# A ninth ring slot, a dt projection with stationary weights, and another matmul order at the router of a hybrid decoder step

**Profiler page.** One profiled execution on the slowest core, in us unless ns is written; L12 is line 12 of the kernel. 1 busy time (PEld: TensorE's weight loads), 2 busy tenths in 40 slices (PEclk: granted clock), 3 DMA queues, 4 the chain that ended last, 5 costly groups with the idle time before them and its releaser, 6 DMA issues.

```text
span 1599.4 us, 16100 instructions
## 1 busy us (share of the span) xinstructions
PE 1473.8 (92%) x6705; PEld 673.8 (42%) x6705; DVE 387.5 (24%) x862; ACT 200.4 (13%) x385; POOL 131.4 (8%) x173
## 2 busy tenths in 40 slices
PE   6999999999999999899998888898789998998896
PEld 4775555554677764333332322322233332322332
DVE  4662425538441113411111101100010101001001
ACT  2223221120440002000000000000000000000002
POOL 0110303212003300000000000000000000000000
PEclk9999999999999999799999999999999999999998
DMA  6433222388944349699999999999999999999995
GB/s 212 147 105 106 73 107 89 126 283 313 331 156 135 106 144 430 272 420 427 428 427 428 426 428 428 427 427 427 426 430 426 428 428 427 427 427 427 427 428 209
DMA packets 82852, 509.30 MB, mean 318 GB/s; under 512 B 9321, under 2 KB 26473, under 8 KB 55361
## 3 DMA queue, kind: packets, MB, share of 16 engines
q1 hardware_dynamic: 78784, 501.99, 77.2%
q0 software_dynamic: 2560, 5.16, 0.8%
q10 hardware_dynamic: 1440, 1.18, 0.4%
HBM read 491.82 MB, written 19.73 MB: 320 GB/s over the span
## 4 chain that ended last, share of the span: by engine, by line
PE 58%; DMA 37%; DVE 3%; ACT 1%; issue 0%; SPq 0%; DVEq 0%; ACTq 0%
DMA ARENA<-in_w_gate_up 19%; DMA ARENA<-in_w_down 16%; PE PS L1749 12%; PE PS L520 10%; PE PS L509 7%; PE PS L1759 5%; PE PS L839 4%; PE PS L809 3%; PE PS L523 2%; PE PS L826 2%; PE PS L1768 2%; PE PS L1735 1%; PE PS L640 1%; DMA ARENA<-in_w_in 1%; PE PS L1772 1%; PE PS L1740 1%
## 5 line engine op out<-in xcount | busy, mean ns | idle before, releaser
L1749 PE MATMUL PS<-ARENA,X 128*64 128x512 f32 x2048 | 458.1, 600 | 32.4 <-DMA ARENA<-in_w_gate_up 31.8
L1749 PEld LDWEIGHTS PS<-ARENA,X 128*64 128x64 f32 x2048 | 142.0, 138 | 328.7 <-issue 255.7
L1759 PE MATMUL PS<-ARENA,X 128*64 128x512 f32 x1024 | 233.4, 602 | 46.4 <-DMA ARENA<-in_w_down 45.7
L520 PE MATMUL PS<-ARENA 128*128 128x512 f32 x384 | 174.3, 603 | 0.0
L1759 PEld LDWEIGHTS PS<-ARENA,X 128*64 128x64 f32 x1024 | 69.9, 138 | 200.9 <-issue 120.0
L2111 DVE TENSOR_SCALAR X<-PS 128x512 f32<-128x512 f32 x32 | 22.1, 692 | 471.8 <-PE PS L1749 471.7
L509 PE MATMUL PS<-ARENA 128*128 128x320 f32 x384 | 105.2, 437 | 0.8 <-DVE ARENA L1059 0.8
L520 PEld LDWEIGHTS PS<-ARENA 128*128 128x128 f32 x384 | 71.0, 192 | 80.8 <-issue 80.4
L1920 ACT ACTIVATE ARENA<-X 128x512 f32<-128x512 f32 x32 | 20.1, 630 | 618.8 <-DVE X L2111 618.8
L2200 POOL DMA_INDIRECT X<-normalized_rows,TEMPS x32 | 32.2, 1005 | 796.9 <-PE PS L1735 755.8
L509 PEld LDWEIGHTS PS<-ARENA 128*128 128x128 f32 x384 | 73.8, 192 | 31.9 <-issue 2.2
(11 more groups left out here) (297 smaller groups left out, 1025.5 us busy)
## 6 DMA issues: line engine op xcount, KB each, us to landing
ARENA<-in_w_gate_up SPq DMA_DIRECT2D x128, 2048.0 KB, 34.1
ARENA<-in_w_down SPq DMA_DIRECT2D x63, 2048.0 KB, 35.8
ARENA<-in_w_in SPq DMA_DIRECT2D x20, 2048.0 KB, 8.3
ARENA<-in_w_out_ssm SPq DMA_DIRECT2D x4, 2048.0 KB, 8.2
ARENA<-in_ssm_in SPq DMA_DIRECT2D x6, 1024.0 KB, 6.9
out_ssm_s<-ARENA SPq DMA_DIRECT2D x6, 1024.0 KB, 7.2
ARENA<-in_w_out_ret SPq DMA_DIRECT2D x2, 2048.0 KB, 8.5
ARENA<-in_w_out SPq DMA_DIRECT2D x2, 2048.0 KB, 7.9
```

Source lines behind the costliest of these rows:

```text
L520: mm = pe.matmul(bank[:, :], tokens, w[:, k, :], start=(k == 0), stop=(k == KT - 1))
L1749: mm = pe.matmul(bank[LANES * h:LANES * (h + 1), :], x, up_slot(slot)[:, q, at + CH * h:at + CH * (h + 1)], start=False, stop=(c == 3 and ...
L1759: mm = pe.matmul(Y_BANK[LANES * h:LANES * (h + 1), :], ACTT[:, q, c, :], down_slot(slot)[:, q, CH * h:CH * (h + 1)], start=False, stop=(c ...
```

**Old kernel.**

| | us |
|---|---|
| median of 3 runs | 1601.29 (1597.19 to 1602.38) |
| the profiled execution, its time | 1601.31 |
| its span in the trace | 1599.4 |
| TensorE matmul busy (PE) | 1473.8, 92% of the span |
| VectorE, ScalarE, GpSimd busy | 387.5, 200.4, 131.4 |
| chain that ended last | PE 58%, DMA 37%, DVE 3%, ACT 1% |
| moved by DMA | 509.30 MB, mean 318 GB/s |

**Task.**

```python
h = rmsnorm(x);  proj = h @ w_in              # q k v g z xbc dt gates
dt = softplus(dt_raw + dt_bias)               # 32 heads; dt_raw = h @ w_in[:, dt columns]
x = x + (sigmoid(g_a)*branch_a + sigmoid(g_b)*branch_b) @ w_out
h2 = rmsnorm(x);  logits = h2 @ w_router + b_router      # 32 experts
gates = softmax(top_k(logits, 4))
for each expert e, its rows:                  # w_gate_up 1024x2048, w_down 1024x1024
    glu, lin = split(rows @ w_gate_up[e] + b)
    y = (min(glu,7) * sigmoid(1.702*glu) * (clip(lin)+1)) @ w_down[e] + b
x = x + sum(gate * y);  return rmsnorm(x), states
```

**Patch.**

- ARENA grows by 256 columns and the ring by a slot, at columns 32768 to 36864, where H2 (32768 to 35840) and the first part of the float32 biases lie. Its first load waits until H2 is written out, and for the logits' copy and the biases. Small tiles move behind it or into constants that the mixer has done with. The loop's chunks take the slots that follow in turn.
- dt: the 32-column weights are stationary, 320 columns move, four K-tiles in four column tiles of the array; VectorE copies the four partial sums, and three matmuls with a folding matrix add and turn them. They stand behind the first step of the next projection. Some semaphores are merged.
- Router: residual(1) goes ahead of the ranks, the sample residual behind expert 0's gather, the second set of lists from the second expert's first up part to the first expert's last. VectorE's count copy moves ahead of the third row tile. Expert 0's gather and transposes use other PSUM banks.

```diff
-SLOTS = 8
+SLOTS = 9
-PHYS = (6, 7, 2, 3, 4, 5, 0, 1)
+PHYS = (6, 7, 2, 3, 4, 5, 0, 1, 8)
...
-        ARENA = sb("ARENA", [P, 38656])
+        ARENA = sb("ARENA", [P, 38912])
...
-            for t in range(TILES):
-                r = ROWS[t]
-                for k in range(KT):
-                    mm = pe.matmul(PS[3][0:r, 32 * t:32 * t + 32], HT[:, k, TOK0[t]:TOK0[t] + r], WDT[:, k, :],
-                                   start=(k == 0), stop=(k == KT - 1))
+            for k in range(KT):
+                part = slice(SSM_HEADS * (k % 4), SSM_HEADS * (k % 4 + 1))
+                mm = pe.matmul(PS[3][part, 0:TOKENS], WDT[:, k, :], HT[:, k, :], start=(k < 4), stop=(k >= 4),
+                               tile_position=(0, SSM_HEADS * (k % 4)))
             mm.then_inc(dt_mm, 1)
+
+            def dt_folded():
+
+                pe.wait_ge(dt_copied, 1)
+                for t in range(TILES):
+                    r = ROWS[t]
+                    mm = pe.matmul(PS[3][0:r, 32 * t:32 * t + 32], DT_PARTS[:, TOK0[t]:TOK0[t] + r],
+                                   const("fold", SSM_HEADS), start=True, stop=True)
+                mm.then_inc(dt_mm, 1)
...
+                if place == 0:
+                    dt_folded()
...
             dve.wait_ge(dt_mm, 1)
+            dve.tensor_copy(DT_PARTS, PS[3][:, 0:TOKENS]).then_inc(dt_copied, 1)
+            dve.wait_ge(dt_mm, 2)
...
-            for n in range(CHUNKS, SLOTS):
+            for n in range(CHUNKS, SLOTS - 1):
                 sp.wait_ge(out_mm, 3 * (n - CHUNKS + 1))
                 load(False, n)
...
+            sp.wait_ge(s_h2, 32)
+            sp.wait_ge(l4_mm, 1)
+            sp.wait_ge(bias_ready, 1)
+            load(False, SLOTS - 1)
             for n in range(SLOTS, EARLY_CHUNKS):
                 sp.wait_ge(line.slot_used, n - SLOTS + 1)
                 load(False, n)
-                if n == SLOTS:
-                    sp.wait_ge(s_h2, 32)
+                if n == 2 * SLOTS:
+                    sp.wait_ge(lists_mm, 2)
...
             residual(0)
+            residual(1)
             pe.wait_ge(wr_ready, 2)
             pe.wait_ge(taken_ready, 1)
...
-            for h in range(2):
-                pe.matmul(ACC[4][NS * h:NS * (h + 1), :], const("ident", NS, NS),
-                          X[0:NS, 2, CH * h:CH * (h + 1)], start=True, stop=True, tile_position=(0, NS * h))
             pe.wait_ge(first_ready, 1)
...
             mm.then_inc(first_mm, 1)
+            for h in range(2):
+                pe.matmul(ACC[4][NS * h:NS * (h + 1), :], const("ident", NS, NS),
+                          X[0:NS, 2, CH * h:CH * (h + 1)], start=True, stop=True, tile_position=(0, NS * h))
...
             def beside_first(c):
                 if c == 0:
-                    residual(1)
                     pe.wait_ge(places_ready, 1)
                     lists(LISTS[:, 0:N_EXPERTS], IN_TOKEN).then_inc(lists_mm, 1)
-
-            def beside_second(c):
-                if c == 0:
+                if c == 3:
                     pe.wait_ge(late_ready, 1)
                     lists(LISTS[:, GATES_AT:GATES_AT + LATE_COLS], LATE).then_inc(lists_mm, 1)
```

More of the change, by code:

```diff
@@ L275, in program @@
         ONE_HEAD = small(SSM_HEADS // 2).bitcast(BF16)
+        DT_PARTS = TEMPS[:, 3072:3392]
         SUMS_LEFT = TEMPS[:, 3072:3392]
@@ L295, in program @@
         silu_xbc = sem("silu_xbc")
-        dt_mm, dt_arg, dt_exp, dt_w, dt_ln, na_ready, dta_ready = (
-            sem("dt_mm"), sem("dt_arg"), sem("dt_exp"), sem("dt_w"), sem("dt_ln"), sem("na_ready"), sem("dta_ready"))
+        dt_copied = sem("dt_copied")
+        dt_mm, dt_arg, dt_logs, dta_ready = (
+            sem("dt_mm"), sem("dt_arg"), sem("dt_logs"), sem("dta_ready"))
         qkv_mm, qkv_evac, rotated = sem("qkv_mm"), sem("qkv_evac"), sem("rotated")
@@ L910, in scalar_mixer @@
             act.wait_ge(s_par, 32)
-            act.activation(NA, a_log, ACT.Exp).then_inc(na_ready, 1)
+            act.activation(NA, a_log, ACT.Exp).then_inc(dt_logs, 1)
             for place, (kind, i) in enumerate(BESIDE_QKV):
@@ L936, in scalar_mixer @@
                     act.wait_ge(dt_arg, 1)
-                    act.activation(ECUM, TOEND, ACT.Exp).then_inc(dt_exp, 1)
-                    act.wait_ge(dt_w, 1)
-                    act.activation(LNW, CUM, ACT.Ln).then_inc(dt_ln, 1)
+                    act.activation(ECUM, TOEND, ACT.Exp).then_inc(dt_logs, 1)
+                    act.wait_ge(dt_arg, 2)
+                    act.activation(LNW, CUM, ACT.Ln).then_inc(dt_logs, 1)
                 if place == 11:
@@ L1089, in vector_mixer @@
             dve.scalar_tensor_tensor(TOEND, DT, -1.0, DT, ALU.mult, ALU.min).then_inc(dt_arg, 1)
-            dve.wait_ge(dt_exp, 1)
-            dve.tensor_scalar(CUM, ECUM, 1.0, None, ALU.add).then_inc(dt_w, 1)
-            dve.wait_ge(dt_w, 1)
+            dve.wait_ge(dt_logs, 2)
+            dve.tensor_scalar(CUM, ECUM, 1.0, None, ALU.add).then_inc(dt_arg, 1)
+            dve.wait_ge(dt_arg, 2)
             chain.link(dve.tensor_scalar(TOEND, CUM, -1.0, None, ALU.add))
@@ L1096, in vector_mixer @@
             chain.link(dve.tensor_tensor(TOEND, TOEND, ECUM, ALU.mult))
-            dve.wait_ge(dt_ln, 1)
+            dve.wait_ge(dt_logs, 3)
             chain.link(dve.tensor_tensor(LNW, LNW, TOEND, ALU.add))
             chain.link(dve.scalar_tensor_tensor(DT, DT, 0.0, LNW, ALU.max, ALU.add))
-            dve.wait_ge(na_ready, 1)
             dve.scalar_tensor_tensor(DTA, DT, -1.0, NA.unsqueeze(1).to_broadcast([P, TILES, 32]),
@@ L1433, in program @@
         RING = [region(SLOT * PHYS[n], SLOT) for n in range(SLOTS)]
-        FIRST_X, FIRST_XG = SMALL[:, 32:544], PS[3]
-        FIRST_XT = PS[2]
+        FIRST_X, FIRST_XG = SMALL[:, 32:544], PS[5]
         H2 = region(32768, 3072).rearrange("p (t n) -> p t n", t=TILES)
@@ L1440, in program @@
         L4 = region(38336, 320)
[L1441 to L1446, removed]
+        IN_LANE = region(36864, 384).bitcast(BF16).rearrange("p (n c) -> p n c", c=LANES)
+        IN_COL = region(37248, 192).bitcast(BF16).rearrange("p (n c) -> p n c", c=N_EXPERTS)
+        IN_TOKEN = region(37440, 192).bitcast(BF16).rearrange("p (n c) -> p n c", c=N_EXPERTS)
+        LATE = region(37632, 6 * LATE_COLS).bitcast(BF16).rearrange("p (n c) -> p n c", c=LATE_COLS)
+        IN_LOOP = region(38752, 6 * LOOP_COLS).bitcast(BF16).rearrange("p (n c) -> p n c", c=LOOP_COLS)
+        DONE = CST[:, C["mask"]:C["k_decay"]]
+        CMP = DONE[:, 0:MAX_OVER * N_EXPERTS].rearrange("p (b e) -> p b e", e=N_EXPERTS)
         ROWS_OF = X[:, :, :].rearrange("p t n -> p (t n)")
@@ L1450, in program @@
         XTE, ACTT = (ROWS_OF[:, 512 * n:512 * (n + 1)].rearrange("p (q h n) -> p q h n", q=4, h=2) for n in (4, 5))
-        YB, SILU = region(32768, 512), region(33280, 512)
-        SPREAD = [region(33792 + 384 * s, 384) for s in range(2)]
-        NF = region(34816, 1024)
+        YB, SILU = DONE[:, 0:512], DONE[:, 1280:1792]
+        SPREAD = [DONE[:, 512 + 384 * s:896 + 384 * s] for s in range(2)]
+        NF = region(36864, 1024)
         OUT = region(0, 3072).rearrange("p (t n) -> p t n", t=TILES)
@@ L1548, in program @@
         EARLY_CHUNKS, LATE_CHUNKS = CHUNKS * EARLY, CHUNKS * (N_EXPERTS - 2 - EARLY)
-        LOOP_SLOTS = range(CHUNKS)
+        LOOP_SLOTS = [(EARLY_CHUNKS + c) % SLOTS for c in range(CHUNKS)]
         LISTS = PS[7]
@@ L1580, in slot_of @@
         def slot_of(late, chunk):
-            return (chunk + CHUNKS) % SLOTS if late else chunk % SLOTS
+            return (chunk + (EARLY_CHUNKS + CHUNKS if late else 0)) % SLOTS
         def landed(late, chunk):
             slot = slot_of(late, chunk)
-            if not late:
-                return s_slot[slot], 16 * (chunk // SLOTS + 1)
-            return s_slot[slot], 16 * (EARLY_CHUNKS // SLOTS + chunk // SLOTS + 1)
+            before = EARLY_CHUNKS if late else chunk + 1
+            times = sum(slot_of(False, n) == slot for n in range(before))
+            if late:
+                times += sum(slot_of(True, n) == slot for n in range(chunk + 1))
+            return s_slot[slot], 16 * times
         def halves(bank):
@@ L1650, in sync_experts @@
                 load_of(c, w_gate_up[1], w_down[1], LOOP_SLOTS[c], s_loop[c])
-            for n in range(2):
-                sp.wait_ge(line.slot_used, EARLY_CHUNKS - 1 + n)
+            for n in range(SLOTS - CHUNKS):
+                sp.wait_ge(line.slot_used, EARLY_CHUNKS + CHUNKS - SLOTS + 1 + n)
                 load(True, n)
@@ L1663, in sync_experts @@
                     load_of(c, up, down, LOOP_SLOTS[c], s_loop[c])
-            for n in range(2, LATE_CHUNKS):
-                sp.wait_ge(line.slot_used, EARLY_CHUNKS - 1 + n)
+            for n in range(SLOTS - CHUNKS, LATE_CHUNKS):
+                sp.wait_ge(line.slot_used, EARLY_CHUNKS + CHUNKS - SLOTS + 1 + n)
                 load(True, n)
@@ L1704, in tensor_experts @@
```

(23 more changed lines are left out.)

**Outcome.** New time over old: 0.9917, so faster.

The changed kernel takes 1585.12 us (median of six, 1583.26 to 1586.20), the kernel before in the same comparison 1596.70 us (six, 1594.73 to 1602.38). The ratio is 0.9917, with a 95% interval of 0.9904 to 0.9930: some 13 us less. The two profiled executions, 1601.31 and 1585.43 us, differ by 15.9 us; that of before was among its slower ones. The forecast was counted from 1601.3 us, the median of the first three executions.

The account below looks back on a forecast made before the run. TensorE was taken to pace the kernel up to about 630 us, then weight transfers at 427 GB/s. The terms 4.9 + 1.8 + 1 + 2.9 = 10.6 us gave 1590.7 us, range 1585.5 to 1597.0.

Parts of the forecast that it names:

- What bounds the kernel: Whole kernel: TensorE paces it up to about 630 us, then the expert weights at 427 GB/s, plus a fixed tail.
- the direction: Whole kernel: faster by over 0.3% at chance 0.86, within 0.3% at 0.11, slower at 0.03.
- the two stages: Up to about 630 us TensorE sets the pace; in the expert stage the weight transfers do.
- The dt projection, 2.9 us forecast: Mixer: four column tiles plus three fold matmuls replace a projection of 5.93 us, for a net gain of 2.9 us.
- TensorE waits about 1.3 us there: At the dt fold: TensorE waits about 1.3 us for VectorE's copy, which its convolution holds up.
- the 0.75 us of the forecast: New dt projection: its matmuls take 0.75 us, priced from the router's logits, which have the same form.
- The ninth slot, 4.9 us forecast: Router: one more weight chunk is loaded in an idle stretch of some 12 us of the transfers, gaining 4.9 us.
- The order at the router, 1.8 us earlier release and 1 us of a second stall forecast: Router: moved matmuls release the first slot about 1.8 us earlier and shrink a second transfer stall by about 1 us.
- the sample residual moved out of the way: Router: the sample residual, 1.89 us, goes behind the first gather; the first release comes about 1.8 us earlier.
- The other moved piece, residual(1): Router: residual(1), 1.92 us, moves into an earlier TensorE wait; the second release comes 3.7 us earlier.
- The clock, named but not priced: Router: if the fuller TensorE keeps its clock up, some more time comes off; no size given.
- The way to slower: TensorE waits for the fold, VectorE steps lose the gain, the ninth load delays others; about 1606 us, slower at 0.03.

**Why the prediction was wrong.**

The main cause of the gain, 13 us timed and 15.9 us between the two profiles, is that the transfers of expert weights stand still for less time at the start of the expert stage: 5.4 us of the first 110 us of loading in place of 16.5. That made the stage 10.3 us shorter. The other 5.6 us between the profiles came from the mixer, where the dt projection alone is worth 6.0 us. Both parts hold something that the forecast's sum left out: TensorE's granted clock no longer falls to its lower level, 2.1 us at dt and some 6 us at the router in these two executions.

Of the 11.1 us of standing still, one trace each gives 6.2 us to the clock (with the old matmul order at the full clock, in the kernel that only spreads the narrow dt matmuls, 10.3 us), 0.8 us to the order of work (9.5 us with the new order) and 4.1 us to the ninth slot (5.4 us).

The forecast was 10.6 us, to 1590.7 us with a lower end of 1585.5; measured were 1585.12 us. What bounds the kernel, the direction and the two stages were right; the sizes were not. Part of the distance is the starting point: 10.6 us off the 1596.7 us of the kernel before in the same comparison is 1586.1 us. And without the router's clock the parts come to 6.0 + 4.1 + 0.8 = 10.9 us, near the 10.6 forecast. That nearness is luck: dt gave 3.1 us more than forecast, the slot 0.8 and the order 2.0 us less.

- **What bounds the kernel.** Right. The weights flow at 427 GB/s before and after, 866.61 and 856.35 us of the stage are filled with them, and of the 11.1 us in which they no longer stand still 10.3 us are kept at the last landing. The tail behind the last landing is 28.3 us before and 28.4 us after.
- **The dt projection, 2.9 us forecast.** It gave 6.0 us: with this part alone in the old kernel the stretch from the dt matmuls to the next projection's second step went from 11.93 to 5.93 us. The failed step is "TensorE waits about 1.3 us there", a wait for VectorE's copy ahead of the fold. It waited for nothing. The wide matmuls ahead of the fold are eight passes and take 3.5 us, and the copy was done 0.9 us before they ended. A wait of 1.3 us comes out of the rows only if that step lasts about 1.8 us, half of it. The projection was halved too: the 0.75 us of the forecast are the second half of the router's logits, 8 passes (records of the trace, two for a float32 matmul), where the whole logits and the whole projection have 16. So the matmuls gave 4.6 us (5.86 to 1.22 from start to start) and not the 5.2 of the forecast; the fold cost 0.7 us, as forecast. (By its own terms, 5.93 less 0.75, 0.8 and 1.3, the forecast is 3.1 us and not 2.9.) And a term was missing: in the course of 5.9 us of narrow matmuls the clock fell to 1.2 GHz, so that the eight passes behind them took 5.6 us where they take 3.5. With the same narrow matmuls set two by two among the wide ones the clock stayed at 2.4 GHz, and the same work took 2.3 us less.
- **The ninth slot, 4.9 us forecast.** Mis-sized: taking it out of the changed kernel raised the median from 1585.1 to 1588.6 us and the time without transfers from 5.4 to 9.3 us, so about 3.9 us. The forecast took the pause for long enough to hold a whole chunk. In the changed kernel the first slot is released 5.1 us earlier than before, only 3.5 us after the ninth load is issued, and the slot fills no more than that. With the slot alone in the kernel before, at the lower clock, the pause did hold the whole chunk, but a second stall further on grew from 2.4 to 3.1 us.
- **The order at the router, 1.8 us earlier release and 1 us of a second stall forecast.** In the profiles the first release came 5.1 us earlier after the first load, with the order alone too. But the reason given, the sample residual moved out of the way, failed: with the old order at the full clock the first release came 54.7 us after the first load, with the new one 54.6 us. The 1.89 us of the sample residual were its length at the lower clock (0.86 to 1.01 at the full one), and most of it passes beside VectorE's matrices in its old place and beside ScalarE's copy in its new one: the gather begins 0.2 us earlier and the matmuls behind it 0.1 us later. What separates the profiles is the clock: gather 5.31 against 2.94 us, first up part 5.13 against 3.44 us. The other moved piece, residual(1), did what was said: at the full clock the second release came 2.1 us earlier (60.8 and 58.7 us after the first load), and the second stall, about 1 us with the old order, was gone. Together the new order saves 0.8 us of standing still by work alone.
- **The clock, named but not priced.** "If the fuller TensorE keeps its clock up through the router, some more comes off" had no number in the sum. The rows had 0.50 in the window at the gather, and the same trace had two lengths for the same matmuls, 5.8 and 3.6 us for eight wide passes at dt.
- **The way to slower.** Nothing of it came: the fold waits for nothing, and the queue on SyncE issues the ninth load 3.5 us before the first release.
- **The scatter.** With the old order the clock fell at the router in three traces of four, with the new order in none of three. Executions of the kernel before reach from 1594.7 to 1606.9 us, those of the changed kernel from 1583.3 to 1586.2 us, and the order alone has 1591.8 to 1595.2 us. Of 25 executions of the kernel before, the seven with the highest mean clock (0.988 or more) took 1594.9 to 1599.2 us, and the five with the lowest (0.984 or less) took 1599.8 us or more. So the clock is a part of the scatter, and of why the ratio gives 13 us where the profiles differ by 15.9. It isn't the whole: four traces with the same new mixer start the expert stage anywhere from 585.4 to 589.7 us, and waits for the mixer's own weights are a part of that.

What stays open: why the new order keeps the clock up. With residual(1) alone put back behind the first up part of the changed kernel, the clock dipped again (gather 4.59 us) but recovered before the up part (3.44 us). The time was 1584.1 us in one execution, whose expert stage happened to begin 3.4 us earlier. Filling that one wait is thus not all of it; moving the sample residual alone was not tried. The split of the 11.1 us also rests on one trace of each kernel.

On swapping the operands, the Trainium skill, page "TensorEngine Tiling (Array Packing)", section "When to Use Tiling", says that a right-hand side 32 wide is a case for the swap with four column tiles. The trace agrees: 5.93 us became 1.28 us, plus 0.7 us to fold the four partial sums.

**What to carry to other kernels.**

When matmuls of one shape have two lengths in a trace, price the difference and look for the work ahead of the slow ones; a block of narrow matmuls can cost time behind itself too (2.1 us here, beside its own 5.9), and either column tiles or setting it among wide ones took that back. When one row prices another piece of work, count the passes of both first. In a stage paced by weight transfers, count the idle time of the transfers over the whole start-up and not at the first pause only. One more slot is worth no more than a chunk's time, no more than the time by which its load leads the first release (3.5 us here, against 4.9 for the chunk), and less what comes back at a later stall. A reordering that seems to save matmul time at a point where another engine sets the pace should be measured at the full clock before it is credited.

**What the runs showed of the hardware.**

- TensorE's granted clock fell to 1.2 GHz while the profile had the engine busy without a gap, in 5.9 us of 48 matmul passes 32 columns wide, and stayed there through some 4 us of wide ones. The Trainium skill, page "TensorE: Matmul & The Clock Gate", section "What's actually happening", says that the gate follows how busy the engine has lately been, and lists the lower level as that of an idle engine. The two levels agree with the rows here; the listing doesn't, since TensorE was 3.00 of 3.00 us busy in the windows in which it fell, and the measurement decides.
- The same matmul order at the router ran at the lower clock in three traces and at the full one in a fourth, and 25 executions of one kernel have mean granted clocks of 0.983 to 0.990. The Trainium skill, page "TensorE: Matmul & The Clock Gate", section "What's actually happening", says of the warm-up at a kernel's start that it varies from run to run; these traces show a variation of the kind in the middle of a kernel.
- The transfers' rate in the steady part was 427 GB/s in every one of the eight traces. In the kernel before it stayed there while TensorE's clock was low: 433 to 439 GB/s in the windows from 669 to 677 us, where the granted clock was 0.50 to 0.57.
